# Attention masks written into PSUM by 64 x 64 products in four tiles of the TensorE array

**Profile.** How to read it: one execution, slowest core, us unless ns; L and a number is a source line. 1 busy time by engine, 2 the same in 40 slices (tenths; PEclk the granted TensorE clock), 3 DMA queues, 4 the chain that set the end, 5 groups by cost and what they waited for, 6 DMA issues and landing times.

```text
span 1195.5 us, 22349 instructions; the slowest of 8 cores (1188.1 to 1195.5 us)
## 1 busy us (share of the span) xinstructions
PE 1090.2 (91%) x6351; PEld 551.1 (46%) x6476; DVE 685.3 (57%) x1335; ACT 563.3 (47%) x1311; POOL 141.0 (12%) x179
## 2 busy tenths in 40 slices
PE   3676989889769999999999999989999999999997
PEld 1332444444435666655554454434444444444443
DVE  5887247666855666665656667624433333347765
ACT  3765447656534655656666555534321111124322
POOL 1000005434510000000000000120003111000011
PEclk9888999999989999999999999999999999999999
DMA  9676538711047322245524796692217855019633
GB/s 209 161 143 115 116 61 140 139 49 43 27 71 107 58 50 55 50 81 87 84 54 81 120 134 125 110 152 41 36 71 77 98 73 66 2 33 226 148 123 124
DMA packets 202935, 111.81 MB, mean 94 GB/s; under 512 B 165696, under 2 KB 190528, under 8 KB 202816
## 3 DMA queue, kind: packets, MB, share of 16 engines
q1 hardware_dynamic: 148352, 67.87, 26.9%
q0 software_dynamic: 54464, 42.51, 23.7%
HBM read 91.30 MB, written 16.84 MB: 90 GB/s over the span
## 4 chain that ended last, share of the span: by engine, by line
PE 66%; DVE 11%; ACT 7%; DMA 7%; issue 7%; DVEq 1%; ACTq 0%; SPq 0%; POOL 0%; POOLq 0%
PE bank L545 17%; PE bank L921 9%; PE bank L881 6%; DMA kqT<-kqn 6%; PE bank L916 5%; PE bank L938 5%; PE bank L957 5%; PE bank L755 3%; PE bank L732 2%; PE bank L914 2%; PE bank L696 2%; PE bank L569 2%; PE bank L563 1%; PE bank L947 1%; ACT PT L1046 1%
## 5 line engine op out<-in xcount | busy, mean ns | idle before, releaser
L545 PE MATMUL bank<-wbuf,hTo 128*128 128x512 bf16 x1119 | 261.3, 380 | 3.3 <-DVE kqn L1317 0.8
L545 PEld LDWEIGHTS bank<-wbuf,hTo 128*128 128x128 bf16 x1152 | 128.8, 119 | 98.9 <-issue 1.2
L1046 ACT ACTIVATE PT<-bank 128x512 bf16<-128x512 f32 x192 | 104.3, 597 | 35.6 <-PE bank L571 35.4
L921 PE MATMUL bank<-hTo,wfc 128*128 128x512 bf16 x496 | 117.5, 379 | 0.8
L1202 ACT ACTIVATE sg<-bank 128x512 f32<-128x512 f32 x64 | 38.2, 597 | 152.0 <-PE bank L921 152.0
L1303 DVE TENSOR_REDUCE ssq<-sqs 128x8 f32<-128x512 f32 x117 | 79.7, 681 | 26.7 <-ACT sqs L1035 24.7
L545 PE MATMUL bank<-wbuf,hTh 128*128 128x512 bf16 x331 | 81.6, 389 | 2.4 <-DVE kqn L1317 1.7
L881 PE MATMUL bank<-hTo,wbuf 128*128 128x512 bf16 x374 | 82.5, 379 | 0.9 <-issue 0.4
L1316 DVE TENSOR_TENSOR tr<-bank,rs 128x128 f32<-128x128 f32 x117 | 34.1, 292 | 80.2 <-ACT rs L995 79.8
L993 ACT ACTIVATE rs<-ssq 128x8 f32<-128x8 f32 x117 | 24.5, 209 | 117.6 <-DVE ssq L1303 117.2
L921 PEld LDWEIGHTS bank<-hTo,wfc 128*128 128x128 bf16 x512 | 50.1, 98 | 60.4
(11 more groups left out here) (211 smaller groups left out, 1953.8 us busy)
## 6 DMA issues: line engine op xcount, KB each, us to landing
wbuf<-w_in POOLq DMA_DIRECT2D x26, 512.0 KB, 6.9
xt<-xs SPq DMA_DIRECT2D x18, 512.0 KB, 5.2
xr<-xs SPq DMA_DIRECT2D x16, 512.0 KB, 4.2
out<-of POOLq DMA_DIRECT2D x16, 512.0 KB, 2.9
scr<-ost SPq DMA_DIRECT2D x32, 130.0 KB, 2.1
nat<-scr SPq DMA_DIRECT2D x32, 130.0 KB, 3.5
ubst<-xs SPq DMA_DIRECT2D x8, 512.0 KB, 4.9
scru<-ubb POOLq DMA_DIRECT2D x16, 256.0 KB, 2.4
```

The source lines that it names most:

```text
L545: mm = pe.matmul(m.banks[tile % 4], lhsT=m.hsrc(b.L0, 128, b.d, c), rhs=W[:, c, :], start=(c == 0), stop=(c == 7))
L921: mm = pe.matmul(B[2 * p + 1], lhsT=wt[:, goff + c, :], rhs=m.hTo[:, c, tok], start=(c == 0), stop=(c == 7))
L1046: act.activation(out=m.PT[e % 4], in_=m.banks[4 + which], func=AF.Exp, scale=0.125).then_inc(s["ex"], 1)
```

**Starting point.**

- time, median of 3 runs: 1198.57 us (1197.71 to 1206.12)
- span of the profiled execution, slowest core: 1195.5 us (cores 1188.1 to 1195.5)
- PE busy: 1090.2 us (91%)
- PE weight loads busy (overlap PE): 551.1 us (46%)
- DVE busy: 685.3 us (57%)
- ACT busy: 563.3 us (47%)
- chain that ended last: PE 66%, DVE 11%, ACT 7%, DMA 7%, issue 7%
- granted clock of TensorE, mean of the core shown: 0.979

**Reference program.**

```python
def _strided_window_attention(q, k, v, n_steps):       # q, k, v: (N, L, H, hd)
    ...
    s = jnp.einsum('nbqhd,nbkhd->nbhqk', qb, k2) * (hd ** -0.5)   # k2: the previous and the own block of 128 keys
    a = jnp.arange(blk)[:, None]
    c = jnp.arange(2 * blk)[None, :]
    dist = blk + a - c
    in_band = (dist >= 0) & (dist <= n_steps)
    exists = (jnp.arange(nb)[:, None, None] > 0) | (c >= blk)[None]
    mask = in_band[None] & exists
    s = jnp.where(mask[None, :, None], s, -jnp.inf)
    ...
```

**Change tried.** The identity is taken as 64 rows by 64 columns. Each bank's mask is written by two products, one for each half of the keys (PSUM partitions 0 to 63 and 64 to 127); bank 4 takes array rows 0 to 63, bank 5 rows 64 to 127. So four products of 512 columns stand where two were, one for each quarter of the array. The constant holds one mask of 256 columns per half, twice, and a product reads it two times over (a broadcast of the two heads); the tile goes from 13 to 9 times 128 columns. The score products, the waits and everything else stay.

```diff
@@ -172,11 +172,10 @@
 
     def sbuf(self):
         self.top = 16512
-        self.cbf = self.alloc("cbf", [128, 13 * 128], BF16)
+        self.cbf = self.alloc("cbf", [128, 9 * 128], BF16)
         self.ident = self.cbf[:, 0:128]
-        self.tri = self.cbf[:, 4 * 128:5 * 128]
-        self.mask4 = self.cbf[:, 5 * 128:9 * 128]
-        self.mask4h = self.cbf[:, 9 * 128:13 * 128]
+        self.mask = [self.cbf[:, k * 128:(k + 2) * 128] for k in (1, 3)]
+        self.halo_mask = [self.cbf[:, k * 128:(k + 2) * 128] for k in (5, 7)]
         dead = self.top
         self.trif = self.alloc("trif", [128, 128], F32)
         self.gqb = self.alloc("gqb", [128, 64], F32)
@@ -548,9 +547,18 @@
 
 def pe_attention(nc, m, s):
     pe = nc.tensor
+
+    def band(xb, yb, mask):
+
+
+        for half in range(2):
+            for bank, rows in ((xb, slice(0, 64)), (yb, slice(64, 128))):
+                out = bank[64 * half:64 * half + 64, :].rearrange("p (i q) -> p i q", i=2)
+                pe.matmul(out, lhsT=m.ident[rows, rows], rhs=mask[half][rows, :].unsqueeze(1).to_broadcast([64, 2, 256]),
+                          start=True, stop=False, skip_group_check=True)
+
     def scores(b, st):
         call = 2 * b.m + st
-        msk = m.mask4h if b.prev_halo else m.mask4
         kT, pkT, qT = m.kT[b.n % 5], m.kT[(b.n - 1) % 5], m.qT[b.n % 5]
         xb, yb = m.banks[4], m.banks[5]
         if st == 0:
@@ -559,8 +567,7 @@
             pe.wait_ge(s["qT"], b.m + 1)
         if call >= 1:
             pe.wait_ge(s["ex"], 2 * call)
-        pe.matmul(xb, lhsT=m.ident, rhs=msk, start=True, stop=False, skip_group_check=True)
-        pe.matmul(yb, lhsT=m.ident, rhs=msk, start=True, stop=False, skip_group_check=True)
+        band(xb, yb, m.halo_mask if b.prev_halo else m.mask)
         for pi in range(2):
             hp = 2 * st + pi
             for kk, kt in ((0, pkT), (1, kT)):
@@ -1799,12 +1806,14 @@
     p = np.arange(128)
     kp, qp = p[:, None], p[None, :]
     ident = np.eye(128, dtype=np.float32)
-    m_prev = np.where(kp >= qp, 0.0, NEG).astype(np.float32)
-    m_cur = np.where(kp <= qp, 0.0, NEG).astype(np.float32)
-    m_halo = m_prev if hf == 1 else np.full((128, 128), NEG, np.float32)
     tri = (kp <= qp).astype(np.float32)
-    cbf = np.concatenate([ident, m_prev, m_cur, m_halo, tri, m_prev, m_cur, m_prev, m_cur,
-                          m_halo, m_cur, m_halo, m_cur], axis=1).astype(NPBF)
+
+    key, query = kp % 64, qp
+    m_cur = [np.where(query < key + half, NEG, 0.0) for half in (0, 64)]
+    m_prev = [np.where(query > key + half, NEG, 0.0) for half in (0, 64)]
+    m_halo = m_prev if hf == 1 else [np.full((128, 128), NEG)] * 2
+    cbf = np.concatenate([ident] + [x for prev in (m_prev, m_halo) for half in range(2)
+                                    for x in (prev[half], m_cur[half])], axis=1).astype(NPBF)
     return cbf, tri
 
 
```

More of the change, by code:

```diff
@@ L139, in dram @@
         self.pT_d = din("pT", [256, T], F32)
-        self.cbf_d = din("cbf", [128, 13 * 128], BF16)
+        self.cbf_d = din("cbf", [128, 9 * 128], BF16)
         self.trif_d = din("trif", [128, 128], F32)
@@ L428, in sp_gla @@
                 sp.dma_start(out=dst, in_=src).then_inc(s["const_b"], 16)
-            sp.dma_start(out=m.cbf[:, 128:13 * 128], in_=m.cbf_d[:, 128:13 * 128]).then_inc(s["mask_in"], 16)
+            sp.dma_start(out=m.cbf[:, 128:9 * 128], in_=m.cbf_d[:, 128:9 * 128]).then_inc(s["mask_in"], 16)
         if u >= 16:
```

**Estimate beforehand.** TensorE was taken to bound the attention stage; one pass of about 0.22 us, 0.02 us stagger and two cuts of about 0.10 us made 0.44 us, saving 0.09 us in 96 steps, 8.6 us: 1190 us, range 1180 to 1208 us.

**Effect.** Run time went down by 0.56%.

| | before | after |
|---|---|---|
| time, median of 10 runs each, side by side | 1199.64 us | 1193.36 us |
| ratio, 95% interval | | 0.9944 [0.9928, 0.9959] |
| span of the profiled execution, slowest core | 1195.5 us | 1194.0 us |
| mean span of the 8 cores in that execution | 1192.7 us | 1187.2 us |
| PE busy | 1090.2 us | 1093.8 us |

The kernel is 6.7 us faster (4.9 to 8.6 us by the interval). Runs in which one die was disturbed, 1260.03 us the longest of after, are in the medians and not in the ratio.

What follows compares the result with a forecast made beforehand.

Steps and rivals of the forecast that it cites:

- one pass with 0.02 us of stagger: Score step, masks: four products of 512 columns stream together, about 0.22 us, plus perhaps 0.02 us of stagger.
- two changes of the cut at about 0.10 us each: Ahead of the scores: array recut from whole to four tiles, then four to two, about 0.10 us each.
- a step of 0.44 us: Score step: masks' pass, stagger and two cuts take 0.44 us, where masks and change took 0.53 us before.
- a saving of 0.09 us: Each score step gets 0.09 us shorter; 96 times that is 8.6 us.
- almost all of it reach the end: Attention stage: TensorE is nearly full, so almost all of the 8.6 us reaches the end, about 1190 us.
- The rival, two passes for four products and 1208 us: Mask tiles sharing 64 rows can't stream at once: 0.10 + 0.43 + 0.10 us, 96 steps lose 10 us; no separate chance.

**Why the prediction was right, and which term was off.**

The main cause of the gain: the four 64 by 64 products stream at once, so that the masks take one pass of 512 columns in place of two; about half of the pass saved is paid back for one more change of the array's cut, which is how it is divided into tiles. It is shown by the kernel with only one of the four products, which took as long as the changed one (ratio to the kernel before 0.9952 against 0.9944, and 0.454 against 0.464 us from the last value product to the first score), and by the kernel with the four products issued twice, which took 0.216 us more a step and 20 us more in all. The shorter constant is not the cause: with the masks written in the scores' own division, two products at once and a constant nearly as short (10 times 128 columns), the kernel was 0.24% slower than the one before.

- The prediction took the four products as one pass with 0.02 us of stagger. Right in kind, and a little less: three of them cost 0.010 us. The Trainium skill, "TensorE: Matmul & The Clock Gate", section "Measured speedup vs the span model", puts each further tile at about 4 ns; by it an estimate for three is 12 ns, and the trace agrees with its 10 ns.
- It took two changes of the cut at about 0.10 us each. Right, a little low in sum: 0.093 us for the first (from a projection's last product to the first mask it is now 0.309 us, and was the 0.216 us that its columns take; the masks' weights were loaded ahead before, and now are not), 0.117 us for the second (0.333 us from the last mask to the first score, less the same 0.216 us). That the second is the change of the cut was shown by writing the masks in the scores' own cut of two halves: there the first score follows the last pass with no gap. The Trainium skill, "TensorEngine Tiling (Array Packing)", section "Key Properties", says that changing the tiling mode drains TensorE; the traces fit that, with about 0.12 us from the start of the last 65-column product to the first in a new cut (0.03 us where the cut stays), but they don't show what fills that time.
- It forecast a step of 0.44 us from the first change to the first score, and a saving of 0.09 us. Measured, from the product ahead of the masks to the first score: 0.556 to 0.464 us behind value products and 0.743 to 0.652 us behind projections, about 0.092 us in both, so 8.8 us of TensorE time in 96 steps.
- It let almost all of it reach the end. This is the step that was mis-sized: 6.7 us of 8.8 us arrived (4.9 to 8.6 us), and 1190 us became 1193.36 us. About 1 us of that difference is not the change's: 1190 us was reckoned from 1198.57 us, and the kernel before took 1199.64 us beside the changed one. Most of the loss lies within the attention stage: from its first score to its last value product it took 440.2 us before and 434.2 us after on the mean of the eight cores of the profiled executions, 6.0 us less where TensorE saved 8.8 us. Steps that wait for something else than TensorE don't give their part. With all mask products left out only 15 us of 32.5 us arrived, and the value products' waits for the exponentials grew from 7.1 to 16.9 us; so the chain through ScalarE is the next limit. Whether it already takes a part at the size of this change is open: six cores show 6.3 to 7.4 us of these waits before and 6.7 to 9.1 us after, 0.6 us more on the mean, too little to settle 2 us.
- The rival, two passes for four products and 1208 us, is refuted: a second set of four cost 0.216 us, not 0.43 us.
- The range, 1180 to 1208 us, also held the time of an unchanged kernel, so what bears the forecast out is the parts of the step and not the range.

In the slowest core of the profiled execution a part of what is missing can be seen at the end of the stage, where the last block has no projections to hide behind. The chain of waits after, core 3:

```profile
771.95 12.47 DMA kqT<-kqn
...
784.52 0.36 DVE kqT L1373
784.88 0.25 issue
785.13 0.64 PE bank L557 x4
```

The last keys and queries took 12.47 us to be transposed by DMA, with the weights of the next stage loading beside it, and the masks of the last block waited 3.3 us for it. That piece is not TensorE's work. That the change made it longer is not shown: over the eight cores it took 9.1 to 12.5 us after and 8.9 to 11.3 us before, and the masks' wait was 0.9 us on the mean after and 0.6 us before. Busy time by engine there, same core (the clock is the last column but two, then the share of the DMA engines and GB/s):

```profile
778.00:782.00 4.00, 3.73 (x20) 1.62 (x20) 0.00 (x0) 0.00 (x0) 0.00 (x0) 1.00 1.14 35
782.00:786.00 4.00, 0.87 (x12) 0.47 (x12) 1.14 (x5) 0.00 (x0) 0.00 (x0) 0.75 1.44 200
786.00:790.00 4.00, 3.27 (x30) 1.27 (x26) 0.85 (x3) 1.74 (x4) 0.00 (x0) 0.50 1.78 179
790.00:794.00 4.00, 3.81 (x16) 1.66 (x17) 0.61 (x2) 2.80 (x4) 0.00 (x0) 0.50 1.70 177
```

TensorE was busy 0.87 of 4 us while it waited, and the granted clock went to half, 1.2 GHz, from 784.0 to 794.2 us; the second to last mask set started at 785.13 us and its first score 0.57 us later, not 0.34 us. In that execution 6 of the 8 cores show a stretch at half clock between 768 and 795 us, in the one before 2 of 8. The other traces go the same way: near the end of the stage 5 of 8 cores show one with a single mask product and all 8 with the masks left out, but 2 of 8 with the four products issued twice and 2 of 8 with the masks in the scores' cut. So half clock there goes with the shorter step, though these are one execution of each.

The same is seen in the mean granted clock of the eight cores over the executions that the ratios use and whose clocks are on record: 0.9793 in 14 of the kernel before, 0.9782 in 9 of the changed one and 0.9757 in 3 with the masks left out. A share of 0.0011 of about 1190 us is 1.3 us, which as an estimate from these numbers is the most that the lower clock can cost out of the 2.1 us that did not arrive.

**What to carry to other kernels.**

Here four products of 64 rows by 64 weight columns shared the array at the price of one; what they cost was one pass plus about 0.1 us for each change of the cut. As an estimate from these runs a change of the cut pays if it saves more than about 220 to 280 columns of streaming (0.093 and 0.117 us, where 512 columns took 0.216 us), so a run of products in one cut should pay better than a change ahead of and behind each short set. Count the changes of the cut in the kernel's order before counting the columns. A saving on the fullest engine is passed on only by the steps that wait for it: what was added there showed in full here, within the interval (20 us of 20.7 us), and what was taken away in part (6.7 us of 8.8 us, 15 us of 32.5 us).

**What was not expected.**

- Behind the change of the cut a product for an idle part of the array started no earlier than its neighbour. With a single mask product, in rows 0 to 63 alone, the first score product on rows 64 to 127, which nothing was using, still started at 703.22 us with the one on rows 0 to 63, 0.33 us behind the mask. Whether the change waits for the whole array is not settled by this: that score product is issued behind the one on rows 0 to 63, and starting in the order of issue would give the same.
- Four weight loads of 64 by 64 are done in the time of one. Their group over the span of core 3 after (busy time as a union, mean ns of one):

```profile
L557 PEld LDWEIGHTS bank<-cbf 64*64 64x64 bf16 x384 | 11.0, 104 | 31.0 <-issue 28.2
```

11.0 us in 96 steps are 0.115 us for the four of a step, and one of them alone takes 0.104 us. So the further loads that the change brings cost nearly nothing.
